# Decoder layer: earlier products and weights, and another bank order, in the mixer and at the ends of the feed-forwards

**Profiler page.** The page is one execution under the profiler, slowest core; times in us unless marked ns, Lnnn a source line. Parts: engine busy times, 40 slices in busy tenths (PEclk is TensorE's granted clock), DMA queues, the critical chain, the costliest instruction groups (busy, mean ns, idle before and its releaser), DMA issues.

```text
span 1060.2 us, 19793 instructions
## 1 busy us (share of the span) xinstructions
PE 1042.2 (98%) x7523; PEld 947.0 (89%) x7523; DVE 779.2 (73%) x1269; ACT 467.4 (44%) x749; POOL 658.8 (62%) x747
## 2 busy tenths in 40 slices
PE   8999999999999999999999999999999999999997
PEld 7999999999999998788667688778899999999987
DVE  7647897687676488599665585477999977777835
ACT  6434444344343254462255626353544433443436
POOL 4948677787776367169732213446887877777840
PEclk8999999999999999999999999999999999999999
DMA  6323244324422434334321102222333444333322
GB/s 202 101 80 96 76 112 116 111 72 113 116 81 84 126 91 127 94 99 122 100 61 41 40 22 61 60 79 70 91 100 100 120 110 119 85 106 110 90 60 81
DMA packets 172258, 98.71 MB, mean 93 GB/s; under 512 B 6787, under 2 KB 167606, under 8 KB 172166
## 3 DMA queue, kind: packets, MB, share of 16 engines
q1 hardware_dynamic: 172064, 97.38, 32.4%
q10 hardware_dynamic: 102, 0.08, 0.0%
HBM read 91.18 MB, written 2.10 MB: 88 GB/s over the span
## 4 chain that ended last, share of the span: by engine, by line
PE 90%; POOL 4%; DVE 2%; ACT 2%; issue 1%; DMA 0%; ACTq 0%; DVEq 0%
PE ps L2455 38%; PE ps L2655 34%; PE ps L580 5%; PE ps L594 4%; POOL wl L1793 2%; PE ps L2490 1%; PE ps L717 1%; PE ps L761 1%; PE ps L740 1%; PE ps L875 1%; POOL pjb L1876 1%; POOL pjb L1874 1%; POOL sw L1873 1%; PE ps L669 1%; PE ps L916 0%
## 5 line engine op out<-in xcount | busy, mean ns | idle before, releaser
L1793 POOL TENSOR_TENSOR wl<-raw,wh 128x256 fp32r<-128x256 f32 x292 | 250.8, 893 | 209.1 <-ACT wh L1902 173.2
L1793 POOL TENSOR_TENSOR wxl<-raw,wxh 128x256 fp32r<-128x256 f32 x240 | 229.1, 980 | 146.0 <-ACT wxh L1902 145.6
L2455 PE MATMUL ps<-ah,wxh 128*128 128x264 f32 (+2 forms) x464 | 123.2, 319 | 0.4 <-DVE al L2195 0.4
L2455 PE MATMUL ps<-ah,wxl 128*128 128x264 f32 (+2 forms) x464 | 123.0, 318 | 0.0
L2455 PE MATMUL ps<-al,wxh 128*128 128x264 f32 (+2 forms) x464 | 122.8, 318 | 0.0
L2455 PE MATMUL ps<-xh,wh 128*128 128x264 f32 (+3 forms) x336 | 102.6, 348 | 2.3 <-DVE h L2220 1.1
L2655 PE MATMUL ps<-xh,wh 128*128 128x264 f32 (+1 forms) x360 | 101.9, 283 | 0.0
L2655 PE MATMUL ps<-xl,wh 128*128 128x264 f32 (+1 forms) x360 | 101.8, 283 | 0.0
L2655 PE MATMUL ps<-xh,wl 128*128 128x264 f32 (+1 forms) x360 | 101.5, 282 | 0.0
L2220 DVE SCALAR_TENSOR_TENSOR h<-ps,h 128x528 f32<-128x528 f32 (+1 forms) x88 | 61.0, 694 | 54.8 <-PE ps L2455 54.8
L2455 PE MATMUL ps<-xl,wh 128*128 128x264 f32 (+3 forms) x336 | 97.4, 332 | 0.0
(11 more groups left out here) (323 smaller groups left out, 3005.5 us busy)
## 6 DMA issues: line engine op xcount, KB each, us to landing
raw<-in_ffn_w_gate SPq DMA_DIRECT2D x44, 512.0 KB, 4.1
raw<-in_ffn_w_up SPq DMA_DIRECT2D x44, 512.0 KB, 4.5
raw<-in_ffn_w_down SPq DMA_DIRECT2D x80, 256.0 KB, 2.8
raw<-in_w_in SPq DMA_DIRECT2D x28, 512.0 KB, 3.9
raw<-in_w_out SPq DMA_DIRECT2D x8, 512.0 KB, 3.4
xin<-in_x SPq DMA_DIRECT2D x4, 512.0 KB, 5.6
raw<-in_ffn_w_down SPq DMA_DIRECT2D x16, 128.0 KB, 2.2
out<-xin SPq DMA_DIRECT2D x4, 512.0 KB, 3.5
```

The lines of the kernel that those rows point to most:

```text
L1793: op = pool.tensor_tensor(dst[:, part], src[:, part], high[:, part].bitcast(F32), ALU.subtract)
L2455: mm = pe.matmul(ps[0:m, bank + a, 0:width], places(lo, PLACE[u], -(-WIDTH[u] // HALF_UNIT))[:, k * P:k * P + m], r[:, tile, t:t + width], ...
```

**Old kernel.**

| what | value |
|---|---|
| time, median of 3 | 1063.01 us (1062.04 to 1063.32) |
| the profiled execution's own time | 1061.95 us |
| its span | 1060.2 us |
| TensorE busy (PE) | 1042.2 us, 98% |
| VectorE busy (DVE) | 779.2 us, 73% |
| GpSimd busy (POOL) | 658.8 us, 62% |
| ScalarE busy (ACT) | 467.4 us, 44% |
| mean granted TensorE clock | 0.996 of full speed |

**Task.**

```python
h = concat([meta_tokens, x])                    # 16 + 512 tokens, 1024 wide
h = h + 0.5 * swiglu(rmsnorm(h), ffn1)          # 1024 -> 2 x 2816 -> 1024
h = h + token_mixing(rmsnorm(h))
h = h + 0.5 * swiglu(rmsnorm(h), ffn2)
out = rmsnorm(h)[:, 16:]

def token_mixing(hn):
    gq, gk, gv, gr, ga, dq, dk, dv, iq, ik, iw = split(hn @ w_in)
    o_gla = gla_mixer(gq, gk, gv, gr, ga, ...)  # gated linear attention, 4 heads
    # sparse attention, 8 heads of 64, rotary embedding on dq, dk, iq, ik
    score = sum_heads(iw * relu(iq @ ik.T))     # the indexer
    keep the 128 best visible keys of each query
    o_dsa = softmax(dq @ dk.T over the kept keys) @ dv
    return concat([o_gla, o_dsa]) @ w_out
```

**Modification.** Five edits of order. The last group's output tile d uses bank pair d mod 4 instead of (d + 3) mod 4, in both feed-forwards, and the waits follow. In the last tiles of the first feed-forward ScalarE makes the high parts of the first two mixer weight units at tiles 3 and 5 instead of 6 and 7. The indexer's logit steps have two of the `dq` products (16 steps) between them instead of one (8 steps): the first step stands before the logits, and the next ones after every second logit step. ScalarE makes the high parts of the third and fourth unit inside the indexer, and of later units right after it has copied out the unit four before. In the attention loop the values of the pair before come right after the logits of the next pair, and the two fill steps follow one another; before, in pairs whose number isn't a multiple of 4, the values stood between the two fill steps.

```diff
--- before.py
+++ after.py
@@ -366,7 +366,7 @@
             if g == 0 and d < PRE_DOWN:
                 return 2 * d
             if g == len(GROUPS) - 1:
-                return 2 * ((d + 3) % 4)
+                return 2 * (d % 4)
 
             return 7 - d % 2 if number else 6
 
@@ -508,6 +508,8 @@
             swap(5 + n, pjb[:, n, c:], sw[:, n % 4, c:])
 
 
+        DQK_BANK = [0, 1, 2, 3, 4, 6, 0, 2]
         V_BANKS = {M_GV: [4, 5, 6, 7, 2], M_DV: [0, 1, 2, 3, 4]}
 
         INDEX = [(b0 + c, hd) for b0 in (1, 3) for hd in range(HEADS) for c in range(2)]
@@ -573,8 +575,8 @@
                 for b, (s, n) in enumerate(blocks):
                     if between and b == 2:
                         between()
-                    if m0 == M_DV and q == 0 and b in (0, 4):
-                        pe.wait_ge(pj_kept, 5 + (6 if b == 0 else 7))
+                    if m0 == M_DV and q == 0 and b in (0, 2):
+                        pe.wait_ge(pj_kept, 5 + (7 if b == 0 else 8))
                     for k in range(2):
                         for c, (xx, ww) in enumerate(((xh, wh), (xl, wh), (xh, wl))):
                             mm = pe.matmul(ps[0:n, V_BANKS[m0][b], :], xx[:, 2 * q + k, s:s + n],
@@ -639,16 +641,18 @@
             pe.wait_ge(iq_his, 8)
             pe.wait_ge(iqs_stacked, 8 * 16)
             pe.wait_ge(iks_stacked, 2 * 16)
-            def dqk_step(k):
-                u = U_MIX + M_DQK
+            def dqk_step(n):
+                r, k = divmod(n, KT)
+                u = U_MIX + M_DQK + r
                 if k == 0:
                     pe.wait_ge(w_split, Q_END[u])
                     pe.wait_ge(tok_kept, 1)
-                mm = product_k(u, 0, P, xh, xl, k, KT, k, 1, Q_PART)
+                mm = product_k(u, DQK_BANK[r], P, xh, xl, k, KT, k, 1, Q_PART)
                 if k == KT - 1:
                     mm.then_inc(w_used, 2)
 
+            dqk_step(0)
             for n, (b, hd) in enumerate(INDEX):
                 q = index_pair(n)
                 if n == 0:
@@ -669,8 +673,8 @@
                         mm = pe.matmul(ps[0:w, 2 * q + a, 0:kn], iqs[:, hd, s:s + w], iks[:, part, k0:k0 + kn],
                                        start=(part == 0), stop=(part == 1))
                 mm.then_inc(idx_done, 1)
-                if n % 4 == 3:
-                    dqk_step(n // 4)
+                if n % 2 and n // 2 + 1 < 2 * KT:
+                    dqk_step(n // 2 + 1)
 
             for t in range(2):
                 q = 2 + t
@@ -681,15 +685,16 @@
                 mm.then_inc(z_done, 1)
 
 
-            for r in range(1, N_DQK):
-                if r == 1:
-                    pe.wait_ge(relu_done, 30)
-                elif r < 4:
-                    pe.wait_ge(gate_abs, r - 1)
-                    pe.wait_ge(gate_neg, r - 1)
+            for r in range(2, N_DQK):
+                if r < 4:
+                    pe.wait_ge(relu_done, 32)
+                elif r < 6:
+                    pe.wait_ge(gate_abs, r - 3)
+                    pe.wait_ge(gate_neg, r - 3)
                 else:
-                    pe.wait_ge(pj_kept, 5 + r - 3)
-                product(U_MIX + M_DQK + r, 2 * (r % 4), P, xh, xl, KT, parts=Q_PART if r < 4 else None)
+                    pe.wait_ge(pj_kept, 5 + (2 if r == 6 else 4))
+                product(U_MIX + M_DQK + r, DQK_BANK[r], P, xh, xl, KT, parts=Q_PART if r < 4 else None)
             for q in range(4):
                 v_unit(M_DV, q, KEYS)
 
@@ -796,14 +801,12 @@
                 if p + 1 < PAIRS:
                     pe.wait_ge(lg_done, 2 * p + 2)
                     logits(p + 1)
-                if p % 4 == 0 and p:
+                if p:
                     values(p - 1)
-                fill_step(KT + 2 * p)
                 if p > 4 and p % 4 == 2:
                     spread_sums(p // 4 - 1, TURNS.index((False, p // 4 - 1)))
-                if p % 4:
-                    values(p - 1)
+                fill_step(KT + 2 * p)
                 fill_step(KT + 2 * p + 1)
                 for n in (2 * p, 2 * p + 1):
                     turn_probs(n, TURNS.index((True, n)))
@@ -1086,6 +1089,8 @@
                     act.wait_ge(acc_done, n - 2)
                 act.activation(key_view(relu_buf[n % 3][0:w, 0:SEEN[b]], b), key_psum(b, w, 2 * index_pair(n)),
                                ACT.Relu).then_inc(relu_done, 1)
+                if n in (13, 21):
+                    hi(U_MIX + M_DQK + (2 if n == 13 else 3))
             u = U_MIX + M_DQK
 
 
@@ -1096,23 +1101,21 @@
                 z = ps[:, 4 + 2 * t:6 + 2 * t, 0:HALF]
                 act.activation(halves(t01[:, t, :]), z, ACT.Relu, scale=-1.0, bias=nba[:, t:t + 1]).then_inc(gate_neg, 1)
                 act.activation(halves(gb[:, t, :]), z, ACT.Abs, bias=ba[:, t:t + 1]).then_inc(gate_abs, 1)
-            hi(u + 2)
-            hi(u + 3)
             for r in range(N_DQK):
-                if r >= 2:
-                    hi(u + r + 2)
                 if r < 4:
-                    keep_part(2 * (r % 4), pjb[:, r, :], u + r, Q_PART)
+                    keep_part(DQK_BANK[r], pjb[:, r, :], u + r, Q_PART)
                 else:
-                    keep(2 * (r % 4), pjb[:, r, :], P, u + r)
+                    keep(DQK_BANK[r], pjb[:, r, :], P, u + r)
+                hi(u + r + 4)
                 if r == 1:
                     act.wait_ge(gate_abs, 2)
                     act.activation(gb[:, :, :], gb[:, :, :], ACT.Exp, scale=-1.0).then_inc(gate_exp, 1)
                 if r == 2:
                     act.wait_ge(gate_exp, 1)
                     act.activation(gb[:, :, :], gb[:, :, :], ACT.Ln, bias=1.0).then_inc(gate_ln, 1)
-            for q in range(4):
-                hi(U_MIX + M_DV + q + 2)
+            for q in range(2):
+                hi(U_MIX + M_DV + q + 4)
             keep_v(dv[:, :, :], M_DV, KEYS, RC_BLK, 5)
 
             hi(U_MIX + M_GQK + 2)
@@ -2037,8 +2040,8 @@
                 for d in range(KT):
                     if d == 1:
                         hi(U_DOWN[number, last, KT - 1])
-                    if d >= 6:
-                        hi(U_MIX + d - 6)
+                    if d in (3, 5):
+                        hi(U_MIX + d // 2 - 1)
                     prep_hi(1, d, hd + d)
                     square(norm + 1, d, hd + d)
 
@@ -2536,7 +2539,7 @@
 
                         if d >= 4:
                             pe.wait_ge(h_done, Y_HD + 8 * a + d - 3)
-                        elif d:
+                        elif d < 3:
                             pe.wait_ge(c_add, 6 * (n + 1))
                         else:
                             pe.wait_ge(h_done, Y_HD)
@@ -2667,10 +2670,10 @@
                         v = U_DOWN[number, last, d]
                         if k0 == 0:
                             pe.wait_ge(w_split, Q_END[v])
-                            if 1 <= d < 4:
+                            if d < 3:
                                 pe.wait_ge(c_add, 6 * (n + 1))
                             else:
-                                pe.wait_ge(h_done, hd + KT * last + (d - 3 if d else 0))
+                                pe.wait_ge(h_done, hd + KT * last + d - 3)
                         down(v, down_bank(last, d, number), order[last], norm, k0, k1, ft + GROUPS[last][0] if d == 0 else None)
 
             pe.wait_ge(consts, 2)
```

**After the run.** Change in run time: -0.21%.

The changed kernel takes 1059.83 us (median of 12 runs, 1058.82 to 1061.24) where the kernel before took 1062.03 us (median of 12). The ratio is 0.9979, 95% interval 0.997 to 0.9987: 2.2 us faster, where 7.0 us were forecast, and outside the forecast's range. (The forecast set out from 1063.01 us, the median of the first three runs of the kernel before.) The span of the profiled execution went from 1060.2 to 1057.6 us. TensorE was busy for 1039.0 us after, and the clock granted to it was 0.995.

The account below looks back on a forecast made before the run. TensorE, busy for 98% of the span, was taken to bound the kernel. The terms 1.7 + 1.0 + 0.7 + 1.1 + 2.9 - 0.4 = 7.0 us gave 1056.0 us, 8 times in 10 between 1053.2 and 1059.5.

Parts of the forecast that it names:

- TensorE's two waits for low parts: Mixer: waits of 0.57 and 0.59 us go, as GpSimd can start the third and fourth unit during the indexer; 1.1 us.
- That TensorE bounds the kernel here: Where the change acts: TensorE, busy for 98% of the span, gains only by closed idle gaps or cheaper products.
- The gap before the indexer: Ahead of the indexer: TensorE's 0.87 us of idle is filled by one step of the next product, counted as 0.7 us.
- The last groups' bank: Last group of each feed-forward: beginning with another bank saves TensorE's waits of 0.85 and 0.83 us for VectorE's eviction; 1.7 us.
- the first mixer weights: First mixer product: its 1.09 us of idle is a wait for weights; made some 9 us sooner, they save about 1.0 us.
- The attention, 2.9 us less 0.4 us of waits: Attention: fifteen of the 20 pairs lose one 0.19 us entry into a fill step, 2.9 us; 0.4 us allowed for small-block waits.
- VectorE's search: Ahead of the attention: the search for the best keys ends later, but VectorE was idle for 10 us before its first attention step.

**Why the forecast of 7.0 us was wrong.**

The kernel became 2.2 us faster and not 7.0, and the main cause is GpSimd's program order in the mixer. GpSimd makes the low part of each weight unit, which TensorE needs for that unit's product, and between these it does the rotary steps on `dq` and `dk` products that are done. With nothing altered but that order, each unit's low part being made ahead of the rotary step that stood before it, the kernel took 1053.38 us instead of 1059.83 (ratios to the kernel before 0.992 and 0.9979). The traces show 5.6 us of this between the product of the gates and the start of the `dv` product, more than the 4.8 us that the forecast was missing.

- **The step that failed** was that TensorE's two waits for low parts, 0.57 and 0.59 us (1.16 us, counted as 1.1), would go because GpSimd can start on the third and fourth unit during the indexer. It did start, about 16 us sooner (443.05 against 458.86 us). But the next thing in its order is the rotary step of the first `dq` product, which needs a copy that ScalarE makes only after the whole indexer and the gates, and then a swap by DMA. That step began at 464.47 us, where it had begun at 464.46 before. GpSimd idled for 11.29 us, the fifth unit's low part waited behind the rotary step, and TensorE waited five times, 4.55 us in all. From there GpSimd needs about 6.7 us for a unit (2.8 for the low part, 3.9 for the rotary step) and TensorE about 5.6 to 5.9 for its product, so the lag doesn't close before `dv`. The forecast looked at what GpSimd could start, and not at what stood next in its order and what that waits for. The Trainium skill, "TensorE: Matmul & The Clock Gate", section "Architectural detail: the array is 16× 32×32, not 1× 128×128", says of the engine queues that "GPSIMD is per-Q7 strict FIFO", that is first in, first out for each of GpSimd's Q7 processors. The trace agrees: the fifth unit's high part was made from 460.36 us, and its low part began only at 468.35 us, behind the rotary step.
- **That TensorE bounds the kernel here, since it is busy for 98% of the span,** was the premise by which every gain ahead of the mixer was counted in full, and it failed in this stretch. In the kernel before, the chain that ended last lay on GpSimd without a break from 458.86 us to the start of `dv` at 498.20 us, and from 463 to 500 us GpSimd was busy for 36.6 of 37 us. So what TensorE won ahead of it could move `dv` only as far as GpSimd's own work there began sooner. A slower TensorE didn't move it either: in the trace of the run with only the attention's order put back, the clock granted to TensorE was 0.50 for about 3 us there and its products took 1.5 us more, but from the gates' product to `dv` 42.42 us passed, in the changed kernel 42.35.
- **The gap before the indexer, 0.7 us**, was filled, but its gain was lost in the same place, and the edit of the indexer that filled it made things worse: with the indexer as before and the other edits kept, the kernel took 1057.6 us, less than with all of them, and `dv` began at 495.69 us instead of 498.02. The longer indexer delays the gates and with them the copy, which gave back the earlier start. How much of that is the seven more product steps in it, and how much VectorE's sums that are slower beside GpSimd's low parts, isn't shown.
- **The last groups' bank (1.7 us) and the first mixer weights (1.0 us)** were right in mechanism. That the first mixer product waits for its weights, and not for VectorE as the trace names, the times in the trace of the kernel before bear out: VectorE's eviction ended at 381.88 us, GpSimd's last piece of that low part at about 382.1 us, and the product began at 382.23 us. The mixer gained 2.44 us at its first norm product, more than the 1.85 us forecast for both, and the second feed-forward's end 1.1 us against 0.83: a closed gap is worth about 0.25 us more than its recorded idle. But of the 2.44 us, 0.18 us was left at the start of `dv`. Of the 2.6 us between the traced spans this is 0.18 us; the attention's 1.26 us and the 1.1 us at the second feed-forward's end lie behind the GpSimd stretch and reached the end in full.
- **The attention, 2.9 us less 0.4 us of waits**, was right in what it counted and mis-sized in what stands against it. Two fill steps together take 1.60 us where two apart take 2 x 0.89 us, and the fill steps won 2.84 us, as forecast. But the stretch won 1.24 us (1.26 against the kernel before) and not 2.5. The values now come right behind the logits and wait for the copies of the probabilities, 0.27 us at the first pair and 0.45 us at the last, and the other products of the loop take 0.9 us more.
- **VectorE's search**, which was taken to have slack, did have it: it ended at 524.5 us, and VectorE was idle for 7.17 us before its first attention step.

**What to carry to other kernels.**

Before counting a wait for an engine as gone because its work can start sooner, read that engine's program order around the wait: what stands ahead of the needed work, and what that in turn waits for. Time won ahead of an engine that limits the next stretch doesn't reach the end unless that engine's own first release moves too; here moving the low parts one rotary step forward there was worth more than the five edits. And when work is moved into another engine's idle time, look at who shares its memory then.

**What the runs showed of the hardware.**

VectorE and GpSimd slowed one another when both worked on operands in SBUF. In the run with the first copy moved into the indexer, VectorE's scaled sum of two tensors over 428 columns took 1.69 us beside GpSimd's rotary step and 0.65 us without it; GpSimd's operation took 1.61 to 1.76 us instead of 1.30. The low parts made inside the indexer took 4.02 us for a unit instead of 2.8, and two sums of VectorE beside them 2.30 us instead of 1.33. The Trainium skill, "SBUF — State Buffer", section "Who interferes with whom", says that a VectorE instruction with two SBUF inputs contends with a GpSimd instruction that reads SBUF, because its second input comes through the read interface that the two share. These rows agree.

Going from the attention's products into a fill step costs TensorE about 0.2 us each time, visible before and after the change: 0.89 us for one step alone, 1.60 us for two in a row.

The clock granted to TensorE in this stretch differed between the runs. In the changed kernel's trace it was 1.00 from the indexer to `dv`, though TensorE stood for 2.25 us ahead of 471.29 us. In the run with the first copy moved it was 0.50, the lower of its two levels (1.2 GHz), from 459 to 465.5 us, after 2.37 us of idle and the start of the gates' product, which took 3.79 us instead of 2.04. In the run with the attention's old order it was 0.50 from 459 to 462 us, after a gates' product at full clock (2.04 us) and no more than 0.29 us of idle.
